# A third block pair peeled, the first bank copied ahead, embedding rows loaded sooner, the first two gate tiles in turn, and GpSimd's second-visit sums held, in a two-block network on one Trainium2 core

## The chip, the cores and the metric

The kernel is one program on 1 core of one Trainium2 chip. The metric is device time in microseconds (us), lower is better. TensorE is called PE, the vector engine DVE, the scalar engine ACT, GpSimd POOL, and the queue that issues DMAs SP.

## The reference

The program computes two transformer-like blocks one after the other on a sequence of 1024 tokens with 1024 channels, all in float32. The first (attention and a routed expert layer) isn't touched here. What matters is the second half of the second block:

```python
h = rms_norm(x, g_ffn_pre[l])
up = h @ w_up[l]
gate_h = causal_dwconv(up[..., :D_FF], ffn_conv_w[l], ffn_conv_b[l])
hid = jax.nn.gelu(gate_h) * up[..., D_FF:]
x = x + rms_norm(hid @ w_down[l], g_ffn_post[l])

ple_gate = jax.nn.sigmoid(rms_norm(x, g_ple_gate[l]) @ w_ple_gate[l])
ple = rms_norm(p[l].astype(x.dtype) @ w_ple_proj[l], g_ple_post[l])
x = x + ple_gate * ple
```

`D_FF` is 3072, `w_up` is 1024 x 6144, `w_down` 3072 x 1024, `w_ple_gate` 1024 x 1024, `w_ple_proj` 256 x 1024. `p` holds the embedding rows, 1024 x 256.

## The kernel before

Channels lie on the 128 partitions, so a tensor of 1024 channels is 8 rows of 128 x 1024 tokens. Every float32 product is made of three: each operand x is split into a high part (the value as fp32r) and a low part (x minus the high part), and PE adds high·high, high·low and low·high. Making highs is ACT's or POOL's work (`weight_high`, `down_high`, `x_high`, `split`), making lows is DVE's or POOL's (`weight_low`, `down_low`, `x_low`, `last_low`).

**The up projection** runs in block pairs (`pair`, 22 of them, the first peeled). A pair multiplies 256 columns of `w_up` (128 of the gate half, 128 of the other) in Strassen's manner: seven half-size products instead of eight, called parts 0 to 6 here. Each part is 12 matmuls of 512 columns (`part`). PE counts each finished part in the semaphore `u_used`. The parts of pair n write four PSUM halves, called banks (`UBANKS[n % 2]`), and parts 4, 5 and 6 add onto banks that must have been read before: part 4 waits for ACT's `first_copy` (`u_p1`), part 5 for DVE's `result_f` and part 6 for `result_22` (both `u_mid`). `result_e` is the sum ahead of `result_f`. Between those, DVE also runs `conv` (two taps over 1024 tokens), `second_half` (the product with `uu`), six `weight_low` for the next pair, and the sums `top_sum` or `bottom_sums` that go to memory. In the normal order DVE's `conv(n)` stands ahead of `result_e(n)`, since a pair's hidden row is finished during the next pair. In the second pair (n = 2) the order is written out: `result_e`, `result_f` and the third sum (written into `uf`, not `uu`) come ahead of `conv`, and ACT copies `uf` to `uu` later. The pairs from n = 4 on are a hardware loop.

**The down projection** is 12 visits (`visit(v)`) of seven parts each, with the same bank rules. Its right-hand side is a window of hidden sums that SP loads; for visit 0 the whole window is made first: ACT `x_first_high(0..6)`, DVE `x_first_low(0..6)`, each 128 x 2048. The semaphore `x_lo` counts the lows. POOL's `down_sums(m)` makes the four weight sums and the last low for visit m.

**The last visit and what follows.** After part 4 of visit 11 PE transposes the embedding rows (`PR`, loaded by SP), DVE and ACT split them, PE multiplies them with `w_ple_proj` (`embedded(0..7)`), and the norm n6 (of the down projection's result) is formed from the squares: `square_sum`, a product with a matrix of means (`add_mean`), `root` on ACT, Newton steps on DVE. Then DVE scales row after row, adds the residual and makes the low row `Bl` (`n7_lo`).

**The gate.** The first gate tile (`product` with `N0["pleg"]`) takes row j as soon as its low part is there, and after each row PE adds that row's squares into the mean of norm n7. `gate_raw(m)` (DVE) scales tile m with that norm's root and so frees the accumulator `acc[m % 2]`. After the third gate tile PE makes the mean of norm n8 (of the embeddings), whose root `R8` DVE needs in `scaled(m)` and `result(m)`; `turn(m)` on PE transposes result m for the output.

SP's queue is in order, and so is each engine's.

## Time and profile before

| | us |
|---|---|
| median of three runs | 3237.39 (3234.96 to 3240.34) |
| profiled execution, its own time | 3240.55 |
| profiled execution, span | 3238.8 |

| engine | busy, share of the span |
|---|---|
| PE | 94% |
| PE weight load | 75% |
| DVE | 76% |
| ACT | 48% |
| POOL | 29% |

The span is that of the instructions in the trace; 1.75 us lie around it. A share is an average over stages. In the trace the up projection's peeled pairs lie at 2408 to 2473 us, its loop until 2816, the last pair and the visits until 3085, the embeddings until 3114, the gate tiles until 3227.

### The profile page before, as it was taken

The page shows a single profiled execution, that of the slowest core. Times are in us where ns is not written, and L with a number is a line of the kernel's source. Part 1 is how long each engine was busy: PE and PEld are TensorE (multiplying, and loading weights), DVE is VectorE, ACT ScalarE, POOL GpSimd, SP SyncE. Part 2 cuts the span into 40 slices and gives each one's busy share as a digit, 9 for nine tenths or more (in the row PEclk, how much of TensorE's full clock was granted, in tenths as well). Part 3 has the DMA queues.
Part 4 walks back from the last instruction along what each step waited for, and adds up shares of the span by engine and source line. Part 5 has one row for each costly group of instructions (what it writes and reads, how often), then busy time and mean ns, then how long its engine had stood idle before and what let it go on. Part 6 is the DMA issues. An engine that isn't in the chain of part 4 may idle for free.

```text
span 3238.8 us, 45088 instructions
## 1 busy us (share of the span) xinstructions
PE 3052.0 (94%) x14741; PEld 2432.0 (75%) x14741; DVE 2470.0 (76%) x3225; ACT 1561.4 (48%) x2154; POOL 952.9 (29%) x523
## 2 busy tenths in 40 slices
PE   6999999888998699999969999999999999989998
PEld 5668776666787588888857888888767888878767
DVE  7788867787554899999966776633398888898876
ACT  4345433667312688888852166311263333444352
POOL 2223332000242111111103433345414444434322
PEclk8999999999999799999989999999999999999999
DMA  7213221341241999999973122133223332454412
GB/s 266 72 53 105 59 72 52 101 121 42 64 167 54 372 379 380 377 381 382 379 271 101 52 84 97 46 111 116 80 98 98 114 109 97 149 175 151 164 63 72
DMA packets 364514, 495.88 MB, mean 153 GB/s; under 512 B 35630, under 2 KB 226012, under 8 KB 364388
## 3 DMA queue, kind: packets, MB, share of 16 engines
q1 hardware_dynamic: 349588, 459.61, 41.5%
q10 hardware_dynamic: 5440, 17.86, 1.7%
q0 software_dynamic: 9360, 16.80, 1.4%
q8 instruction: 71, 1.16, 0.1%
q14 instruction: 55, 0.45, 0.0%
HBM read 424.93 MB, written 80.77 MB: 156 GB/s over the span
## 4 chain that ended last, share of the span: by engine, by line
PE 52%; DVE 7%; SPq 4%; DMA 2%; issue 2%; ACT 1%; POOL 0%; DVEq 0%; ACTq 0%; POOLq 0%
PE acc L449 6%; PE acc L451 6%; PE acc L450 6%; PE acc L2048 3%; PE acc L2049 3%; PE acc L2050 3%; PE acc L3540 2%; PE acc L3542 2%; PE acc L3541 2%; SPq L1951 1%; PE acc L2067 1%; PE acc L2069 1%; PE acc L2068 1%; PE Y L3540 1%; PE Y L3542 1%
## 5 line engine op out<-in xcount | busy, mean ns | idle before, releaser
L422 POOL TENSOR_TENSOR whi<-wraw,one 128x1024 fp32r<-128x1024 f32 (+1 forms) x129 | 244.4, 1894 | 1167.2 <-PE acc L451 881.1
L449 PE MATMUL acc<-Ah,whi 128*128 128x512 f32 x1344 | 533.9, 397 | 1.5 <-DVE Al L1547 0.9
L451 PE MATMUL acc<-Ah,wlo 128*128 128x512 f32 x1344 | 525.1, 391 | 0.0
L450 PE MATMUL acc<-Al,whi 128*128 128x512 f32 x1344 | 524.9, 391 | 0.0
L2161 DVE TENSOR_TENSOR mlo<-mraw,mhi 128x1024 fp32r<-128x1024 f32 x256 | 307.1, 1223 | 38.2 <-ACT mhi L2105 25.1
L424 POOL TENSOR_TENSOR wlo<-wraw,whi 128x1024 fp32r<-128x1024 f32 (+1 forms) x129 | 319.2, 2474 | 10.1
L449 PEld LDWEIGHTS acc<-Ah,whi 128*128 128x128 f32 x1344 | 252.7, 188 | 69.0 <-issue 15.3
L2105 ACT ACTIVATE mhi<-mraw 128x1024 fp32r<-128x1024 f32 x256 | 268.0, 1063 | 75.0 <-PE acc L2050 53.0
L450 PEld LDWEIGHTS acc<-Al,whi 128*128 128x128 f32 x1344 | 252.8, 188 | 55.1 <-issue 3.1
L451 PEld LDWEIGHTS acc<-Ah,wlo 128*128 128x128 f32 x1344 | 252.6, 188 | 54.3
L2048 PE MATMUL acc<-mhi,XTh 128*128 128x512 f32 x512 | 204.1, 399 | 3.5 <-DVE XTl L2156 3.5
L2050 PE MATMUL acc<-mhi,XTl 128*128 128x512 f32 x512 | 200.8, 392 | 0.0
L2049 PE MATMUL acc<-mlo,XTh 128*128 128x512 f32 x512 | 200.8, 392 | 0.0
L1997 POOL DMA_INDIRECT Xs<-h2rows,IDC x33 | 39.7, 1202 | 432.1 <-DVE IDC L2194 407.4
L449 PE MATMUL acc<-Bh,whi 128*128 128x512 f32 x384 | 152.8, 398 | 3.0 <-DVE Bl L737 3.0
L451 PE MATMUL acc<-Bh,wlo 128*128 128x512 f32 x384 | 149.5, 389 | 0.0
L2167 DVE TENSOR_TENSOR mlo<-mraw,mhi 128x1024 fp32r<-128x1024 f32 x128 | 148.2, 1219 | 0.4 <-ACT mhi L2111 0.2
L2111 ACT ACTIVATE mhi<-mraw 128x1024 fp32r<-128x1024 f32 x128 | 133.2, 1066 | 16.6 <-PE acc L2069 7.6
L450 PE MATMUL acc<-Bl,whi 128*128 128x512 f32 x320 | 124.6, 389 | 0.0
L1509 ACT ACTIVATE PT<-XX 128x512 f32<-128x512 f32 (+2 forms) x192 | 83.9, 488 | 69.9 <-PE XX L1373 69.5
L2048 PEld LDWEIGHTS acc<-mhi,XTh 128*128 128x128 f32 x512 | 96.9, 189 | 24.4 <-DVE XTl L2156 2.9
L1244 DVE TENSOR_SCALAR_CACHE_REDUCE junk<-SC,bs 128x384 bf16<-128x384 f32 (+3 forms) x128 | 112.3, 877 | 3.4
(819 smaller groups left out, 7425.3 us busy)
## 6 DMA issues: line engine op xcount, KB each, us to landing
mraw<-in_exp_w SPq DMA_DIRECT2D x512, 256.0 KB
mraw<-in_exp_w SPq DMA_DIRECT2D x128, 512.0 KB, 11.8
wraw<-in_w_in SPq DMA_DIRECT2D x72, 512.0 KB, 3.9
TT<-in_ada_w SPq DMA_DIRECT2D x32, 512.0 KB, 3.8
TT<-gates SPq DMA_DIRECT2D x32, 512.0 KB, 4.5
wraw<-in_w_up SPq DMA_DIRECT2D x44, 256.0 KB, 3.7
C<-in_w_up SPq DMA_DIRECT2D x44, 256.0 KB, 3.8
hidS<-TS SPq DMA_DIRECT2D x12, 768.0 KB, 4.3
```

Of the source, the lines that this page charges most:

```text
L422: ch(pool.tensor_tensor(hi[:, r, 0:k, 0:m], wraw[:, r, 0:k, 0:m], one[:, 0:1].unsqueeze(2).broadcast_to([P, k, m]), ALU.mult))
L424: pool.tensor_tensor(lo[:, r, 0:k, 0:m], wraw[:, r, 0:k, 0:m], hi[:, r, 0:k, 0:m].bitcast(F32), ALU.subtract).then_inc(w_lo, 1)
L449: pe.matmul(o, hi[:, hr, j, 0:m], ih[:, k0 + j, cols], start=(j == 0), stop=False)
L450: pe.matmul(o, hi[:, hr, j, 0:m], il[:, k0 + j, cols], start=False, stop=False)
L451: last = pe.matmul(o, lo[:, hr, j, 0:m], ih[:, k0 + j, cols], start=False, stop=(j == k - 1))
L2048: pe.matmul(o, XTh[:, k, :], mhi[:, k, cols], start=(k == 0), stop=False)
L2049: pe.matmul(o, XTh[:, k, :], mlo[:, k, cols], start=False, stop=False)
L2050: last = pe.matmul(o, XTl[:, k, :], mhi[:, k, cols], start=False, stop=(k == UPS - 1))
L2105: act.activation(mhi[:, q, :], mraw[:, q, :], ACT.Copy).then_inc(S("up_hi"), 1)
L2111: act.activation(mhi[:, UPS + j, :], mraw[:, UPS + j, :], ACT.Copy).then_inc(S("down_hi"), 1)
L2161: dve.tensor_tensor(mlo[:, q, :], mraw[:, q, :], mhi[:, q, :].bitcast(F32), ALU.subtract)\
L2167: dve.tensor_tensor(mlo[:, q, :], mraw[:, q, :], mhi[:, q, :].bitcast(F32), ALU.subtract)\
```

## The change

Five edits, each in another stretch:

1. The third pair (n = 3) takes the order of the second: DVE runs `early_pair` for n = 2 and n = 3, and ACT copies `uf` to `uu` there too.
2. In those two pairs ACT's `first_copy` stands ahead of `conv_first`.
3. DVE makes only `x_first_low(0..3)` ahead of visit 0, and 4 to 6 behind the first two additions of visit 0. POOL waits for all seven lows before it begins the sums of visit 1.
4. SP issues the two loads of the embedding rows ahead of those of `w_ple_proj` and of the first residual row.
5. PE runs the first and second gate tile in turn: from row 3 on, row j of tile 0, the mean of its squares, and then row j - 3 of tile 1. The mean of norm n8 moves from behind the third tile to behind row 3 of the fourth, and DVE reads the second tile (`gate_raw(1)`) ahead of the five sums of squares for n8 instead of between them.

```diff
 def _(pool):
...
         down_sums(VISIT0)
+        pool.wait_ge(S("x_lo"), 7)
         for v in range(1, VISITS):
             down_sums(VISIT0 + v)
...
 def _(act):
...
         def pair(n, p, land=None, stored=None, first=False):
+            if first:
+                first_copy(n, p)
             conv_first(act, n, 1 - p, stored)
-            first_copy(n, p)
+            if not first:
+                first_copy(n, p)
...
             if first:
-                act.wait_ge(S("u_mid"), 6 + 3)
-                act.wait_ge(S("second_row"), 2)
+                act.wait_ge(S("u_mid"), 3 * n + 3)
+                act.wait_ge(S("second_row"), n)
                 act.activation(uu[:, hi_tok], uf, ACT.Copy).then_inc(S("u_copied"), 1)
...
         pair(2, 0, 128, 64, True)
-        pair(3, 1, 128, 64)
+        pair(3, 1, 128, 64, True)
...
 def _(dve):
...
-        result_e(2, 0)
-        result_f(2, 0)
...
-        dve.wait_ge(S("u_copied"), 4)
-        pair(3, 1)
+        def early_pair(n, p):
+            result_e(n, p)
+            result_f(n, p)
+            dve.wait_ge(S("u_mid"), 3 * n + 2)
+            dve.wait_ge(S("u_used"), 7 * n + 4)
+            dve.tensor_tensor(uf, UBANKS[p][3], uf, ALU.add).then_inc(S("u_mid"), 1)
+            if n == 2:
+                bottom_rest()
+            conv(n, 1 - p)
+            weight_low(dve, n + 1, 0, 1 - p)
+            weight_low(dve, n + 1, 1, 1 - p)
+            second_half(n, 1 - p)
+            dve.sem_inc(S("second_row"), 1)
+            weight_low(dve, n + 1, 2, 1 - p)
+            weight_low(dve, n + 1, 3, 1 - p)
+            result_11(n, p)
+            weight_low(dve, n + 1, 4, 1 - p)
+            if p:
+                bottom_sums(hidden(1)[:, hi_tok])
+            else:
+                top_sum()
+            result_12(n, p)
+            weight_low(dve, n + 1, 5, 1 - p)
+            scaled_12()
+            result_21(n, p)
+            dve.wait_ge(S("u_copied"), n + 2)
+
+        early_pair(2, 0)
+        early_pair(3, 1)
...
         result_21(n, 0)
-        for i in range(1, 7):
+        for i in range(1, 4):
             x_first_low(i)
...
             add_to(e, b, False)
             dve.sem_inc(S("u_mid"), 1)
+            if v == 0:
+                for i in range(4, 7):
+                    x_first_low(i)
...
 def _(sp):
...
+        sp.wait_ge(S("u_used"), LAST + 1)
+        p_rows = A["p_2"][0, 0].rearrange("(b s p) n -> p b s n", p=P, s=2)
+        for r in range(2):
+            sp.dma_start(PR[:, :, r * 256:r * 256 + 256], p_rows[:, :, r, :]).then_inc(S("p_in"), 16)
         sp.wait_ge(S("u_lo"), 6 * (VISIT0 + VISITS - 1) + 6)
         sp.wait_ge(S("u_last_lo"), VISIT0 + VISITS)
...
         residual(7)
-        sp.wait_ge(S("u_used"), LAST + 1)
-        p_rows = A["p_2"][0, 0].rearrange("(b s p) n -> p b s n", p=P, s=2)
-        for r in range(2):
-            sp.dma_start(PR[:, :, r * 256:r * 256 + 256], p_rows[:, :, r, :]).then_inc(S("p_in"), 16)
...
 def _(pe):
...
         pe.wait_ge(S("n6_root_used"), 1)
-        product(pe, N0["pleg"], 0, Bh, Bl, free=take(0), ready=(S("n7_lo"), 0), after=square_mean)
-        for m in range(1, KD):
-            product(pe, N0["pleg"] + m, m % 2, Bh, Bl, free=take(m % 2))
-            if m == 2:
+        BEHIND = 3
+
+        def gate_rows(r, j):
+            for h in range(2):
+                o = acc[r][:, h * HALF:(h + 1) * HALF]
+                cols = slice(h * HALF, (h + 1) * HALF)
+                pe.matmul(o, whi[:, r, j, :], Bh[:, j, cols], start=(j == 0), stop=False)
+                pe.matmul(o, whi[:, r, j, :], Bl[:, j, cols], start=False, stop=False)
+                last = pe.matmul(o, wlo[:, r, j, :], Bh[:, j, cols], start=False, stop=(j == KD - 1))
+            if j == KD - 1:
+                last.then_inc(w_used, 1)
+
+        pe.wait_ge(w_lo, N0["pleg"] + 1)
+        pe.wait_ge(acc_free[0], take(0))
+        for j in range(KD):
+            pe.wait_ge(S("n7_lo"), j + 1)
+            gate_rows(0, j)
+            square_mean(j)
+            if j == BEHIND:
+                pe.wait_ge(w_lo, N0["pleg"] + 2)
+                pe.wait_ge(acc_free[1], take(1))
+            if j >= BEHIND:
+                gate_rows(1, j - BEHIND)
+        for j in range(KD - BEHIND, KD):
+            gate_rows(1, j)
+
+        def mean8(j):
+            if j == 3:
                 pe.wait_ge(S("n8_sum"), 1)
                 pe.wait_ge(S("n7_root_used"), 1)
                 add_mean(pe, S8, True, True, "n8_mean")
+
+        for m in range(2, KD):
+            product(pe, N0["pleg"] + m, m % 2, Bh, Bl, free=take(m % 2), after=mean8 if m == 3 else None)
             for t in TURNS[m]:
                 turn(t)
...
 def _(dve):
...
         gate_raw(0)
-        for p in (3, 4, 5):
-            square_sum(p)
         gate_raw(1)
-        for p in (6, 7):
+        for p in range(3, 8):
             square_sum(p)
         dve.sem_inc(S("n8_sum"), 1)
         gate_raw(2)
```

On DVE, at the start of the third pair, before (`C` and `acc` in the rows of `result_e` and `result_f`, `TT` with `ug` is `conv`, `UWL` is `weight_low`):

```order
L3219 TENSOR_TENSOR ug_196<-ug_196,TT_57 128x512
L3224 TENSOR_TENSOR uu_197<-Y,C_56 128x512
L3150 SCALAR_TENSOR_TENSOR TT_57<-ug_196,VEC_65,TT_57 128x1023
L3150 SCALAR_TENSOR_TENSOR TT_57<-ug_196,VEC_65,TT_57 128x1022
L2850 TENSOR_TENSOR UWL_187<-C_56,UWH_186 128x512
L3198 TENSOR_TENSOR C_56<-TT_57,acc0 128x512
L2850 TENSOR_TENSOR UWL_187<-US_188,UWH_186 128x512
L3156 TENSOR_TENSOR TT_57<-TT_57,uu_197 128x1024
L3203 TENSOR_TENSOR C_56<-acc1,C_56 128x512
```

and of the change:

```order
L3223 TENSOR_TENSOR ug_196<-ug_196,TT_57 128x512
L3228 TENSOR_TENSOR uu_197<-Y,C_56 128x512
L3202 TENSOR_TENSOR C_56<-TT_57,acc0 128x512
L3207 TENSOR_TENSOR C_56<-acc1,C_56 128x512
L3284 TENSOR_TENSOR C_56<-acc1,C_56 128x512
L3154 SCALAR_TENSOR_TENSOR TT_57<-ug_196,VEC_65,TT_57 128x1023
L3154 SCALAR_TENSOR_TENSOR TT_57<-ug_196,VEC_65,TT_57 128x1022
L2851 TENSOR_TENSOR UWL_187<-C_56,UWH_186 128x512
L2851 TENSOR_TENSOR UWL_187<-US_188,UWH_186 128x512
L3160 TENSOR_TENSOR TT_57<-TT_57,uu_197 128x1024
```

The three sums (two into `C`, then a third into `C` where it was `uu`) now stand ahead of the two rows of `conv`.

On DVE, between the last pair and visit 0, before (a low has the name of its window, `T2l`, `Al`, `T3l`, `T4l`; the row with `acc0` alone is visit 0's first addition, the copy into `TS` belongs to the last hidden row):

```order
L3311 TENSOR_TENSOR T3l_195<-T3l_195,T3h_194 128x2048
L3311 TENSOR_TENSOR Al_53<-Al_53,Ah_52 128x4x512 x2
L3311 TENSOR_TENSOR T4l_193<-T4l_193,T4h_192 128x2048
L3345 COPY TT_57<-acc0 128x512
L3347 TENSOR_TENSOR TT_57<-acc0,TT_57 128x512
L3150 SCALAR_TENSOR_TENSOR TT_57<-ug_196,VEC_65,TT_57 128x1023
L3150 SCALAR_TENSOR_TENSOR TT_57<-ug_196,VEC_65,TT_57 128x1022
L3380 COPY TS_200<-TT_57 128x512
L3345 COPY C_56<-acc1 128x512
```

and of the change:

```order
L3322 TENSOR_TENSOR T3l_195<-T3l_195,T3h_194 128x2048
L3356 COPY TT_57<-acc0 128x512
L3358 TENSOR_TENSOR TT_57<-acc0,TT_57 128x512
L3322 TENSOR_TENSOR Al_53<-Al_53,Ah_52 128x4x512 x2
L3322 TENSOR_TENSOR T4l_193<-T4l_193,T4h_192 128x2048
L3154 SCALAR_TENSOR_TENSOR TT_57<-ug_196,VEC_65,TT_57 128x1023
L3154 SCALAR_TENSOR_TENSOR TT_57<-ug_196,VEC_65,TT_57 128x1022
L3394 COPY TS_200<-TT_57 128x512
L3356 COPY C_56<-acc1 128x512
```

The first two additions of the visit moved ahead of three lows; `conv` and the first addition to `C` stay behind all lows.

On PE, around row 3 of the first gate tile (`acc0` is the first tile, `acc1` the second, `Y` the mean), before:

```order
L449 MATMUL acc0<-Bh_54,whi_50 128x512
L450 MATMUL acc0<-Bl_55,whi_50 128x512
L451 MATMUL acc0<-Bh_54,wlo_51 128x512
L669 MATMUL Y<-TT_57,meanD_61 128x512 x2
L449 MATMUL acc0<-Bh_54,whi_50 128x512
```

and of the change:

```order
L3714 MATMUL acc0<-Bh_54,whi_50 128x512
L3715 MATMUL acc0<-Bl_55,whi_50 128x512
L3716 MATMUL acc0<-Bh_54,wlo_51 128x512
L669 MATMUL Y<-TT_57,meanD_61 128x512 x2
L3714 MATMUL acc1<-Bh_54,whi_50 128x512
L3715 MATMUL acc1<-Bl_55,whi_50 128x512
L3716 MATMUL acc1<-Bh_54,wlo_51 128x512
L3714 MATMUL acc1<-Bh_54,whi_50 128x512
L3715 MATMUL acc1<-Bl_55,whi_50 128x512
L3716 MATMUL acc1<-Bh_54,wlo_51 128x512
L3714 MATMUL acc0<-Bh_54,whi_50 128x512
```

Behind each mean, row j - 3 of the second tile now stands ahead of the first tile's next row.

## Rows read from the trace of the kernel before

**Rows 1.** The page, part 1: busy time, share of the span, instructions.
```profile
PE 3052.0 (94%) x14741; PEld 2432.0 (75%) x14741; DVE 2470.0 (76%) x3225; ACT 1561.4 (48%) x2154; POOL 952.9 (29%) x523
```

**Rows 2.** The waits of PE over the span: us in total, times, longest.
```profile
PE acc L3627 <- issue: 7.0, 2, 6.4
...
PE acc L449 <- DVE Bl L737: 3.0, 5, 1.0
...
PE acc L3540 <- ACT TT L2970: 1.1, 1, 1.1
```

**Rows 3.** Busy time by engine, third block pair; PEclk is the granted clock.
```profile
2446.00:2473.00 27.00, 21.66 (x88) 17.07 (x87) 23.91 (x29) 9.26 (x15) 7.89 (x5) 0.94 0.41 121
```

**Rows 4.** Timeline of PE, third and fourth pair: start us, us, idle before, releaser.
```profile
2465.69 0.50 PE L3540 MATMUL acc<-Ah,UWH 128*128 128x512 f32 x1 [4.20 <-DVE C L3203]
...
2470.15 0.39 PE L3540 MATMUL acc<-T4h,UWH 128*128 128x512 f32 x1
...
2486.49 0.39 PE L3540 MATMUL Y<-Ah,UWH 128*128 128x512 f32 x1
```

**Rows 5.** Timeline of DVE, second and third pair.
```profile
2441.41 2.60 DVE L3150 SCALAR_TENSOR_TENSOR TT<-ug,VEC,TT 128x1023 f32<-128x1023 f32 x2 [0.16 <-DVE TS L3169]
...
2456.75 0.69 DVE L3224 TENSOR_TENSOR uu<-Y,C 128x512 f32<-128x512 f32 x1 [0.15 <-DVE ug L3219]
...
2464.95 0.69 DVE L3203 TENSOR_TENSOR C<-acc,C 128x512 f32<-128x512 f32 x1
```

**Rows 6.** Timeline of PE, first visit of the down projection.
```profile
2855.77 0.77 PE L3627 MATMUL acc<-Ah,UWH 128*128 128x512 f32 x1 [6.44 <-issue]
...
2860.67 0.47 PE L3627 MATMUL acc<-Ah,UWH 128*128 128x512 f32 x1 [0.53 <-issue]
```

**Rows 7.** Timeline of DVE, last pair and first visit.
```profile
2817.70 3.52 DVE L3150 SCALAR_TENSOR_TENSOR TT<-ug,VEC,TT 128x1023 f32<-128x1023 f32 x2 [0.46 <-ACT TT L2857]
...
2842.87 2.29 DVE L3311 TENSOR_TENSOR T3l<-T3l,T3h 128x2048 fp32r<-128x2048 f32 x1
...
2851.67 3.34 DVE L3311 TENSOR_TENSOR T4l<-T4l,T4h 128x2048 fp32r<-128x2048 f32 x1
...
2856.61 2.60 DVE L3150 SCALAR_TENSOR_TENSOR TT<-ug,VEC,TT 128x1023 f32<-128x1023 f32 x2 [0.15 <-DVE TT L3347]
...
2859.82 0.69 DVE L3345 COPY C<-acc 128x512 f32<-128x512 f32 x1
```

**Rows 8.** Timeline of SP, PE and DVE, last visit.
```profile
3066.41 1.14 SPq L3527 DMA_DIRECT2D PL<-in_p  x2
...
3074.92 3.68 PE L3636 MATMUL acc<-ident,PL 128*128 128x128 f32 x16 [4.52 <-DMA PL<-in_p]
...
3082.39 0.69 DVE L3347 TENSOR_TENSOR C<-Y,C 128x512 f32<-128x512 f32 x1 [2.29 <-PE Y L3629]
...
3093.93 0.94 PE L669 MATMUL Y<-TT,meanD 128*128 128x512 f32 x1 [2.26 <-DVEq L3444]
```

**Rows 9.** Timeline of PE and DVE, gate tiles (rows in order of time).
```profile
3124.99 0.50 PE L449 MATMUL acc<-Bh,whi 128*128 128x512 f32 x1 [0.51 <-DVE Bl L737]
...
3139.45 0.79 PE L449 MATMUL acc<-Bh,whi 128*128 128x512 f32 x1
...
3142.55 0.79 PE L449 MATMUL acc<-Bh,whi 128*128 128x512 f32 x1
...
3149.63 1.23 DVE L3799 TENSOR_TENSOR TT<-acc,TT 128x1024 f32<-128x1024 f32 x1 [0.16 <-DVE TT L686]
...
3153.88 0.39 PE L449 MATMUL acc<-Bh,whi 128*128 128x512 f32 x1
...
3164.76 1.88 PE L669 MATMUL Y<-BG,meanD 128*128 128x512 f32 x4
...
3185.92 1.22 DVE L3799 TENSOR_TENSOR TT<-acc,TT 128x1024 f32<-128x1024 f32 x1
...
3202.66 1.06 PE L3669 MATMUL XX<-ident,C 128*128 128x128 f32 x8 [1.53 <-ACTq L3767]
```

18 lines of the change are left out of this document (removed).

## The prediction

> **What bounds the kernel now.** I read the page first: PE is busy for 94% of the span [rows 1], so only places where PE stands still can pay. The waits of PE show where those are in the stretches of this change [rows 2]: two waits at the first visit of the down projection (7.0 us), five for `Bl` in the first gate tile (3.0), one for ACT's copy (1.1). The timelines add a wait of 4.20 for DVE in the third pair [rows 4], 4.52 for the embedding rows and 2.26 ahead of the n6 mean [rows 8], and 1.53 ahead of a turn [rows 9]. The reader should see that each stands in another stretch, and that the granted clock sinks behind the longer ones: in the third pair it averages 0.94 [rows 3]. A part is 12 matmuls, and the third gate tile, 48 matmuls, lasts from 3153.88 to 3164.76 = 10.88 [rows 9], so a part costs 2.72 at 2.4 GHz. The part that starts at 2465.69, behind the 4.20 wait, ends at 2470.15 = 4.46 [rows 4]. A low spell (1.2 GHz) thus costs 1.74 wherever PE has work in it. Five edits, so five questions: is the wait gone, or does it come back a step later?
>
> **Edit 1 and 2, the third pair.** PE reaches part 5 of pair 4 at 2486.49 [rows 4], five parts of 2.72 behind its start, so pair 4 starts at 2472.9. Pair 3 holds 1.13 and 4.20 of waiting [rows 2, 4], 1.74 of low clock, and some 0.4 in which matmuls behind a wait come wider apart: 7.5. Without these PE enters pair 4 at 2465.4 and wants `result_f(4)` for part 5, 13.6 later, at 2479.0. Will DVE have it? DVE's last addition of pair 2 starts at 2456.75 and ends at 2457.44 [rows 5]. Now three additions follow, 0.7 each and a little spacing, and `conv(3)` starts at 2459.7. In the peeled pair 2 DVE took from 2441.41 to 2456.75 = 15.34 from `conv` to the start of its last addition [rows 5]. Pair 3 has `bottom_sums` for `top_sum`, two additions more, 1.44. Its last addition so starts at 2459.7 + 15.3 + 1.4 = 2476.5. From there a pair in the normal order needs 2464.95 + 0.69 - 2456.75 = 8.89 to the end of `result_f` [rows 5]: 2485.4. PE wants it at 2479.0 and waits 6.4 in all, first for `first_copy(4)`, which in pair 4 again stands behind `conv_first`. Before, PE reached this same part at 2486.49 without a wait [rows 4]. The stall is not removed, it moves one pair on: DVE is some ten us late here and works as long on a pair as PE. Gain 1.1. The low spell that before fell into the third pair now falls into pair 4, behind this reference point: +1.74. I take **+0.7**. Lower bound -2.5 (no low spell, the two extra additions hidden). Upper bound +3.8: the additions and taps of DVE that read two SBUF tiles stretch beside POOL's work, `conv` from 2.60 to 3.52 [rows 5, 7], and three to four such stretches fit. ACT's earlier copy in pair 2 meets a `result_e` that DVE isn't yet ready for: 0, and hidden by DVE's own queue.
>
> **Edit 3, the first visit.** Before, PE stands 6.44 ahead of part 4 until 2855.77, since the first addition of the visit is behind seven lows, and 0.53 ahead of part 5, which starts at 2860.67 [rows 6]. The last lows take 3.34 each beside POOL's sums, against 2.29 alone [rows 7]. Now: the fourth low starts at 2842.87 and takes 2.2 to the next instruction, two additions 0.8 each end at 2846.6, the fifth low at 2848.9. PE wants part 4 at 2855.77 - 6.44 = 2849.3: the wait is gone, with 0.4 to spare. The other two lows end at 2853.3, as POOL waits. But part 5 needs the first addition into `C`, and `conv` and a copy stand between: from the start of `conv` to its end, 2859.82 + 0.69 - 2856.61 = 3.90 [rows 7], gives 2857.3. PE is at part 5 at 2852.0, so 5.3 of waiting come back there. And POOL, released by the seventh low, starts exactly as `conv` does. Its cost by the nearest row: `conv` took 3.52 beside POOL's sums at 2817.70 and 2.60 at 2856.61, where POOL had just finished [rows 7], +0.92, and the copy waits for the second sum, some 1.2: 2859.4, or 1.3 sooner than before. The low spell fell before in part 4 and was half covered by the 0.53 wait; now it falls in part 5, at most +1.74. I take half, **-0.4**. Bounds -3.4 (no collision, no low spell) and +0.5. Behind POOL's wait queue the weight sums of visit 1, for which ACT's highs wait; they end near 2860, PE enters visit 1 two parts after 2859.4: covered by those parts, and by up to 3 us exposed if not.
> The Trainium skill, SBUF — State Buffer, Who interferes with whom, says the port pair of DVE and GpSimd is an exclusive lock, so that the second one blocks for the whole instruction, and that a DVE instruction with two SBUF inputs falls under it. The rows agree (2.29 against 3.34). By that rule the collision at 2853.3 is certain and the sum is as above; read as mere sharing, it would be 2857.3 and the edit worth 2.1 more.
>
> **Edit 4, the embedding rows.** The loads were issued at 3066.41 and the transposes began at 3074.92 [rows 8], 8.5 later, with the loads of `w_ple_proj` and of a residual row just ahead of them. PE was ready for them at 3074.92 - 4.52 = 3070.4, behind part 4; part 0 was done four parts earlier, at 3059.5. There they leave now, and even at 8.5 land at 3068. That wait is gone, and the transposes run at the full clock. Does the chain shorten as much? No: DVE's addition at 3082.39 waited 2.29 for PE [rows 8]; now PE is early and DVE, with its squares and three additions, bounds: -2.1 for all that follows, the embeddings' splits and squares up to the mean. The mean ran in a low spell behind 2.26 of idleness: its first matmul shows 0.94 [rows 8]. At the full clock a mean costs 3.10 - 1.36 = 1.74 (the step at 3139.45 less a row's six matmuls, below), at the low one up to twice that; I take -1.2, if the low spell stays in the two embedding products ahead, which have about 2 to spare. PE now idles some 6 us there. **-3.3**, bounds -4.0 and -1.0. Ahead of the moved loads nothing is delayed: those of `w_ple_proj` wait for the last low of the weights, which comes later.
>
> **Edit 5, the gate tiles.** Row 7 of the first tile and its mean take 3142.55 - 3139.45 = 3.10; rows 3 to 6 waited for `Bl` [rows 9]. A row of the second tile is 10.88 / 8 = 1.36. From row 3, at 3124.99 as before, each step takes 4.46, more than DVE needs for a row (3.9): row 7 starts at 3142.8, its mean ends at 3145.9, 3.4 later than before. Both tiles are done at 3145.9 + 4 x 1.36 = 3151.4, 2.5 sooner than 3153.88. But the third tile needs `acc[0]`, freed by `gate_raw(0)`, which hangs on that mean: it started at 3149.63, ends 8.3 after the mean's end [rows 9], now 3154.2. So PE gains nothing: the third tile starts 0.4 late, behind 2.8 of idleness. Then the n8 mean: from 3164.76 to behind row 3 of the fourth tile, 3154.3 + 10.88 + 5.44 = 3170.6, 5.9 later. DVE's chain from this mean to the start of `gate_raw(3)` is 3185.92 - 3164.76 = 21.16 [rows 9] and holds nothing but root, `scaled` and `result`; it frees `acc[1]` for the sixth tile, which now waits to some 3193. And `gate_raw(4)`, later in the same queue, is what lets ACT copy the first output row, for which PE waited 1.53 already until 3202.66 [rows 9], so no slack remains. POOL's splits stretch a different part of this chain and give back 1 to 2. **+4.5**, bounds -2.5 (the mean's lateness is slack) and +7.6 (carried in full, plus one low spell). I choose near the upper end because the row at 3202.66 shows a wait.
>
> **Sum.** +0.7 - 0.4 - 3.3 + 4.5 = +1.5, against the profiled execution's 3240.55 (span 3238.8 and 1.75 around it): 3242.05. This execution lies 3.16 above the median 3237.39, so the forecast is **3238.9**.
>
> **Rivals.** First, the peeled pair works: DVE catches up and pair 4 doesn't wait. Then PE keeps the 7.5 by which pair 4 starts sooner: 3238.9 - 0.7 - 7.5 = 3230.7. Against it: DVE would have to be 6.4 faster than its own rows. Chance 0.08. Second, the late n8 mean has slack and the turn of tiles gives its 2.5: 3238.9 - 7.0 = 3231.9. For it: DVE idles before the mean. Against it: the 1.53 wait. Chance 0.13. Third, on the other side, the same mean is carried in full, 5.9, and both new idle times of PE (2.8 ahead of the third tile, over 3 ahead of the sixth) bring a low spell of 1.74 each: edit 5 costs 9.4 to 9.8, 3244.0. It decides as soon as the sixth tile starts after 3195 in the old count. Chance 0.22. My forecast 0.55; the rest 0.02.
>
> **From this to the numbers.** Measured against 3237.39, 0.2% is 6.5 us, about what a measurement of this kernel can tell from no change. The two faster cases lie at that edge, so 0.16 faster; the slower case too, with the forecast's upper tail 0.22; same 0.62. The range takes in both sides and the unknown lock and clock costs: 3229 to 3248; the forecast's own is 3233 to 3244.
>
> **What would show it.** In the profile after: no wait in the third pair, but PE waiting about 5 to 7 in pair 4 for ACT's copy and DVE's `result_f`; no wait at part 4 of visit 0, some 7 at part 5, `conv` above 3 us there; no wait on the load of the rows, the first embedding product behind DVE's `pTl`; the third gate tile idle 2 to 3 us behind `gate_raw(0)`, the sixth waiting 3 or more. The forecast is wrong if DVE's time per pair differs beside POOL, or if the sixth tile starts on time.

## The result and the profile after

| us, median | before | after |
|---|---|---|
| 12 runs each | 3237.06 (3232.20 to 3241.23) | 3242.43 (3238.69 to 3246.22) |
| profiled execution, its own time | 3240.55 | 3244.42 |
| profiled execution, span | 3238.8 | 3242.7 |

The ratio is 1.0018, with an interval of 1.0010 to 1.0026: 5.8 us slower, between 3.2 and 8.4 (the medians differ by 5.4). The loss is clear of no change, and it lies just under the 0.2% that the prediction set as its bound.

The page of the kernel after, part 1, answers to [rows 1]:

```profile
PE 3055.6 (94%) x14741; PEld 2436.5 (75%) x14741; DVE 2461.0 (76%) x3225; ACT 1560.4 (48%) x2155; POOL 947.8 (29%) x523
```

No engine's share moved. ACT has one more instruction, its second copy of `uf`. The waits of PE in the kernel after (us in total, times, longest) show what became of those of [rows 2]:

```profile
PE acc L3641 <- issue: 6.9, 1, 6.9
...
PE acc L3694 <- DVEq L3435: 5.6, 1, 5.6
PE acc L449 <- DVEq L3841: 5.5, 2, 3.1
...
PE XX L3554 <- ACT C L2971: 2.9, 1, 2.9
...
PE Y L3554 <- DVE C L3207: 2.2, 1, 2.2
...
PE acc L3714 <- DVE Bl L737: 1.6, 2, 1.1
```

In this order: part 5 of visit 0; the first embedding product; the third and the sixth gate tile; parts 4 and 5 of the fourth block pair; rows 2 and 3 of the first gate tile. Of the two waits at visit 0 one is left, ahead of another part, that for ACT's copy has moved a pair on and grown from 1.1, and of the five for `Bl` two are left.

The two traces differ by stretch like this (us, from the start of a PE instruction to the start of another; kernels named e... are told below):

| stretch | before | after | after - before | predicted |
|---|---|---|---|---|
| first pair of the peeled ones to the fifth pair (edits 1, 2) | 83.72 | 85.08 | +1.36 | +0.7 |
| first visit to last visit (edit 3) | 220.49 | 220.87 | +0.38 | -0.4 |
| last visit to first gate tile (edit 4) | 57.14 | 52.99 | -4.15 | -3.3 |
| first gate tile to last turn (edit 5) | 119.06 | 124.82 | +5.76 | +4.5 |

With +0.50 that the trace of after already has when the first of these pairs starts, ahead of every edit, and 0.1 of rounding and rest, this is the 3.9 between the spans.

**The block pairs.** Window of busy time by engine in the kernel after (PE, PEld, DVE, ACT, POOL, then the granted clock, DMA share, GB/s), the third pair and the fourth:

```profile
2446.00:2473.00 27.00, 27.00 (x121) 22.37 (x120) 22.35 (x25) 10.43 (x18) 11.14 (x7) 1.00 0.37 105
2473.00:2500.00 27.00, 21.87 (x82) 17.11 (x81) 21.82 (x25) 8.89 (x13) 10.22 (x8) 0.87 0.45 135
```

Against [rows 3] the third pair is full: 27.00 of 27.00 busy at a clock of 1.00. The next 27 us are now busy for 21.87, about as the third pair was, at 0.87 where it had 0.94. The timeline of PE there (start, us, instruction, idle before and releaser) answers to [rows 4]:

```profile
2479.76 0.50 PE L3554 MATMUL XX<-Ah,UWH 128*128 128x512 f32 x1 [2.89 <-ACT C L2971]
...
2486.60 0.50 PE L3554 MATMUL Y<-Ah,UWH 128*128 128x512 f32 x1 [2.24 <-DVE C L3207]
```

And that of DVE, which answers to [rows 5]:

```profile
2458.86 0.69 DVE L3207 TENSOR_TENSOR C<-acc,C 128x512 f32<-128x512 f32 x1
2459.58 0.69 DVE L3284 TENSOR_TENSOR C<-acc,C 128x512 f32<-128x512 f32 x1
2460.19 2.59 DVE L3154 SCALAR_TENSOR_TENSOR TT<-ug,VEC,TT 128x1023 f32<-128x1023 f32 x2
...
2485.86 0.69 DVE L3207 TENSOR_TENSOR C<-Y,C 128x512 f32<-128x512 f32 x1 [0.23 <-DVE TT L3160]
```

The additions run ahead of `conv(3)`, which starts at 2460.19, and `result_f(4)` ends at 2486.55; 2459.7 and 2485.4 had been worked out.

**The first visit.** The timeline of PE in the kernel after answers to [rows 6]:

```profile
2850.21 0.47 PE L3641 MATMUL acc<-Ah,UWH 128*128 128x512 f32 x1
...
2860.15 0.77 PE L3641 MATMUL acc<-Ah,UWH 128*128 128x512 f32 x1 [6.94 <-issue]
```

That of DVE answers to [rows 7]:

```profile
2852.18 2.29 DVE L3322 TENSOR_TENSOR T4l<-T4l,T4h 128x2048 fp32r<-128x2048 f32 x1
2854.39 3.48 DVE L3154 SCALAR_TENSOR_TENSOR TT<-ug,VEC,TT 128x1023 f32<-128x1023 f32 x2
2858.01 1.26 DVE L3394 COPY TS<-TT 128x512 f32<-128x512 f32 x1
2859.30 0.69 DVE L3356 COPY C<-acc 128x512 f32<-128x512 f32 x1
```

And the first of POOL's sums for visit 1 stands beside it:

```profile
2854.55 2.24 POOL L2745 TENSOR_TENSOR US<-draw 128x512 f32<-128x512 f32 x1 [14.93 <-DVE T4l L3322]
```

Part 4 starts with no wait, part 5 with 6.94. The seventh low takes 2.29 (3.34 before), and the stretching has gone from the lows to the taps of `conv`, 3.48, which start while POOL does. The whole 30 us around it have a clock of 0.83 in their window:

```profile
2850.00:2880.00 30.00, 23.06 (x89) 18.37 (x88) 25.99 (x29) 10.03 (x19) 12.80 (x8) 0.83 0.30 98
```

**The last visit.** The timelines of SP, DVE and PE answer to [rows 8]. SP's queue of the kernel after:

```profile
3061.78 1.10 SPq L3531 DMA_DIRECT2D PL<-in_p  x2
```

DVE of the kernel after, its addition of the last visit:

```profile
3081.93 0.69 DVE L3358 TENSOR_TENSOR C<-Y,C 128x512 f32<-128x512 f32 x1 [0.15 <-DVE TT L3366]
```

PE of the kernel after, the transposes, the first embedding product and the mean:

```profile
3072.47 1.91 PE L3650 MATMUL acc<-ident,PL 128*128 128x128 f32 x16
...
3085.47 0.80 PE L3694 MATMUL acc<-pTh,whi 128*128 128x512 f32 x1 [5.63 <-DVEq L3435]
...
3093.77 1.88 PE L669 MATMUL Y<-TT,meanD 128*128 128x512 f32 x4
```

The rows' transposes take 1.91 instead of 3.68 and wait for nothing, DVE's addition no longer waits for PE (0.15 behind its own work), and the mean follows the embedding products without idleness.

**The gate.** Both timelines answer to [rows 9]. PE of the kernel after:

```profile
3142.65 1.88 PE L669 MATMUL Y<-TT,meanD 128*128 128x512 f32 x4
...
3152.46 0.52 PE L449 MATMUL acc<-Bh,whi 128*128 128x512 f32 x1 [2.45 <-DVEq L3841]
...
3170.51 1.88 PE L669 MATMUL Y<-BG,meanD 128*128 128x512 f32 x4
...
3194.16 0.77 PE L449 MATMUL acc<-Bh,whi 128*128 128x512 f32 x1 [3.09 <-DVEq L3841]
...
3236.68 1.09 PE L3683 MATMUL Y<-ident,C 128*128 128x128 f32 x8 [3.51 <-DVEq L3851]
```

DVE of the kernel after, the starts of `gate_raw(0)` and `gate_raw(3)`:

```profile
3151.03 1.23 DVE L3840 TENSOR_TENSOR TT<-acc,TT 128x1024 f32<-128x1024 f32 x1 [0.16 <-DVE TT L686]
...
3192.73 1.22 DVE L3840 TENSOR_TENSOR TT<-acc,TT 128x1024 f32<-128x1024 f32 x1
```

From row 4 of the first tile on PE no longer waits for `Bl`; it waits 2.45 for `gate_raw(0)` and 3.09 for `gate_raw(3)`. The n8 mean starts 58.65 behind the first tile (3170.51 - 3111.86; before 3164.76 - 3113.77 = 50.99), 7.66 later. The last turn behind the n8 mean: 3236.68 - 3170.51 = 66.17. From the mean to the start of `gate_raw(3)` it is 3192.73 - 3170.51 = 22.22, where it was 21.16.

DVE's last scaled tile, `gate_raw(7)`, waits for PE's last product in both kernels, before:

```profile
3227.68 1.23 DVE L3799 TENSOR_TENSOR TT<-acc,TT 128x1024 f32<-128x1024 f32 x1 [5.31 <-PE acc L451]
```

and after:

```profile
3231.53 1.22 DVE L3840 TENSOR_TENSOR TT<-acc,TT 128x1024 f32<-128x1024 f32 x1 [5.30 <-PE acc L451]
```

### The profile page after: what moved, and what is told of

Its sections match the earlier page's. It is cut to its first block, busy times and chain, and to the rows that moved or that the text cites. A ratio compares the mean times of both kernels' runs of the same rounds, so it can differ in the third digit from the quotient of the medians.

```text
span 3242.7 us, 45090 instructions
## 1 busy us (share of the span) xinstructions
PE 3055.6 (94%) x14741; PEld 2436.5 (75%) x14741; DVE 2461.0 (76%) x3225; ACT 1560.4 (48%) x2155; POOL 947.8 (29%) x523
## 4 chain that ended last, share of the span: by engine, by line
PE 52%; DVE 7%; SPq 2%; DMA 2%; issue 2%; ACT 1%; POOL 0%; DVEq 0%; ACTq 0%; POOLq 0%
PE acc L449 6%; PE acc L451 6%; PE acc L450 6%; PE acc L2048 3%; PE acc L2049 3%; PE acc L2050 3%; PE acc L3555 2%; PE acc L3554 2%; PE acc L3556 2%; DMA mraw<-in_exp_w 1%; PE acc L2067 1%; PE acc L2069 1%; PE acc L2068 1%; PE Y L3554 1%; PE Y L3556 1%
## 5 line engine op out<-in xcount | busy, mean ns | idle before, releaser
L449 PE MATMUL acc<-Bh,whi 128*128 128x512 f32 x352 | 139.8, 397 | 5.5 <-DVEq L3841 5.5
L451 PE MATMUL acc<-Bh,wlo 128*128 128x512 f32 x352 | 138.2, 393 | 0.0
L450 PE MATMUL acc<-Bl,whi 128*128 128x512 f32 x288 | 113.3, 393 | 0.0
```

Source lines behind the costliest of these rows:

```text
L449: pe.matmul(o, hi[:, hr, j, 0:m], ih[:, k0 + j, cols], start=(j == 0), stop=False)
L450: pe.matmul(o, hi[:, hr, j, 0:m], il[:, k0 + j, cols], start=False, stop=False)
L451: last = pe.matmul(o, lo[:, hr, j, 0:m], ih[:, k0 + j, cols], start=False, stop=(j == k - 1))
```

## The experiments

All ratios are to the kernel before on the same chip; "before" in each row is its median there.

| kernel | median | before | ratio | interval |
|---|---|---|---|---|
| e1_gate_only | 3244.29 | 3236.77 | 1.0019 | 1.0009 to 1.0029 |
| e2_rows_only | 3236.18 | 3236.77 | 0.9997 | 0.9988 to 1.0006 |
| e3_mean_back | 3237.03 | 3236.77 | 1.0005 | 0.9996 to 1.0014 |
| e4_pair_back | 3239.70 | 3236.77 | 1.0013 | 1.0004 to 1.0022 |
| e5_down_only | 3238.33 | 3237.42 | 1.0007 | 0.9998 to 1.0016 |
| e6_no_hold | 3243.99 | 3237.42 | 1.0021 | 1.0012 to 1.0031 |
| e7_c_first | 3241.24 | 3237.42 | 1.0009 | 1.0000 to 1.0018 |
| e8_half_rows | 3233.76 | 3237.42 | 0.9992 | 0.9983 to 1.0001 |
| e9_mean_late | 3241.64 | 3237.24 | 1.0011 | 1.0002 to 1.0020 |
| e10_peel_only | 3238.27 | 3237.24 | 0.9998 | 0.9989 to 1.0007 |
| e11_rows_half | 3232.76 | 3237.24 | 0.9988 | 0.9979 to 0.9997 |
| e12_rows_half_c | 3234.10 | 3237.24 | 0.9989 | 0.9980 to 0.9999 |

An interval is some 3 us to each side, so most single edits can't be told from no change by time alone. The traces give each stretch by itself (us, same ends as in the table above, plus where the sixth gate tile starts behind the first):

| kernel | pairs | visit 0 to 1 | last visit to gate | sixth gate tile | gate to last turn |
|---|---|---|---|---|---|
| before | 83.72 | 30.09 | 57.14 | 76.18 | 119.06 |
| after | 85.08 | 30.47 | 52.99 | 82.30 | 124.82 |
| e1 | 83.61 | 29.51 | 57.14 | 80.46 | 124.10 |
| e2 | 83.63 | 29.34 | 53.18 | 76.35 | 119.24 |
| e3 | 85.11 | 29.07 | 53.43 | 76.86 | 119.73 |
| e4 | 84.25 | 29.63 | 53.30 | 80.72 | 123.23 |
| e5 | 83.71 | 29.55 | 53.38 | 76.41 | 119.29 |
| e6 | 84.84 | 32.92 | 52.99 | 82.30 | 124.82 |
| e7 | 84.89 | 21.94 | 53.88 | 82.29 | 124.82 |
| e8 | 84.87 | 30.08 | 52.59 | 74.30 | 117.18 |
| e9 | 84.22 | 29.52 | 57.90 | 80.09 | 123.84 |
| e10 | 85.13 | 29.74 | 56.13 | 76.35 | 119.21 |
| e11 | 84.81 | 30.13 | 52.62 | 74.38 | 117.26 |
| e12 | 83.71 | 21.97 | 53.69 | 74.40 | 117.28 |

### Edit 5 alone

The kernel before with the two first gate tiles in turn, the late n8 mean and DVE's new order there.

```diff
-        product(pe, N0["pleg"], 0, Bh, Bl, free=take(0), ready=(S("n7_lo"), 0), after=square_mean)
...
+            gate_rows(0, j)
+            square_mean(j)
...
+                gate_rows(1, j - BEHIND)
...
-            if m == 2:
...
+            product(pe, N0["pleg"] + m, m % 2, Bh, Bl, free=take(m % 2), after=mean8 if m == 3 else None)
```

> The kernel before with edit 5 alone (two gate tiles in turn, the n8 mean behind row 3 of the fourth tile, the second tile read ahead of the sums of squares). My account: the loss of the whole change sits here. Third gate tile starts within 0.3 us of before's place in its stretch although both tiles are done some 4 us sooner, the sixth tile starts 5 to 6 us late, total +4.5 to +6. Rival (the loss is spread, or comes from the up projection): at most +2.

The gate stretch is 124.10, +5.0, and the time 1.0019. The other stretches are within the scatter that the table shows. Alone this edit is as slow as the whole change (1.0018), so it carries the loss; what the other four give or cost together, time can't tell.

### Edit 4 alone

```diff
+            sp.dma_start(PR[:, :, r * 256:r * 256 + 256], p_rows[:, :, r, :]).then_inc(S("p_in"), 16)
         sp.wait_ge(S("u_lo"), 6 * (VISIT0 + VISITS - 1) + 6)
         sp.wait_ge(S("u_last_lo"), VISIT0 + VISITS)
...
-            sp.dma_start(PR[:, :, r * 256:r * 256 + 256], p_rows[:, :, r, :]).then_inc(S("p_in"), 16)
```

> The kernel before with edit 4 alone (embedding rows loaded ahead). My account: the wait of 4.5 us on the load goes, DVE then bounds, so the n6 mean starts 2.1 to 2.4 sooner and the rest 3.3 to 3.6: -3 to -3.6. Rival (the wait was worth its length): -4.5 to -6. Rival (hidden anyway): 0.

The stretch from the last visit to the gate is 53.18, -3.96, but the time is 0.9997, -3.9 to +1.9 us in its interval. The section on why the prediction was right says what that leaves.

### The late n8 mean: taken back, and alone

Kernel after, mean behind the third tile again:

```diff
-        def mean8(j):
-            if j == 3:
+        for m in range(2, KD):
+            product(pe, N0["pleg"] + m, m % 2, Bh, Bl, free=take(m % 2))
+            if m == 2:
...
                 add_mean(pe, S8, True, True, "n8_mean")
-
-        for m in range(2, KD):
-            product(pe, N0["pleg"] + m, m % 2, Bh, Bl, free=take(m % 2), after=mean8 if m == 3 else None)
```

> The changed kernel with one part of edit 5 undone: the n8 mean stands behind the third gate tile again; DVE's order stays as changed. The five sums of squares are done at 3161.2 in the trace of the change, the third tile at 3163.3, so the mean has nothing to wait for. If the late mean is what costs: sixth tile waits less than 1 us, total -4.5 to -6 against the changed kernel. If the turn itself (the later n7 mean) costs: less than -1.

The opposite edit, in the kernel before: the mean moved behind row 3 of the fourth tile and nothing else:

```diff
-        for m in range(1, KD):
-            product(pe, N0["pleg"] + m, m % 2, Bh, Bl, free=take(m % 2))
-            if m == 2:
+
+        def mean8(j):
+            if j == 3:
...
                 add_mean(pe, S8, True, True, "n8_mean")
+
+        for m in range(1, KD):
+            product(pe, N0["pleg"] + m, m % 2, Bh, Bl, free=take(m % 2), after=mean8 if m == 3 else None)
```

> The kernel before with one thing changed: the n8 mean stands behind row 3 of the fourth gate tile (it stood behind the third tile); the tiles are not taken in turn and DVE's order is the old one. If the mean's place alone makes the loss of edit 5: the mean starts 5.4 later, the sixth tile 4 to 6 later, from the first gate tile to the last turn 123 to 125 us instead of 119.1, total +4 to +6. Rival (the loss needs the turn too): under +1.5.

The first is back at 1.0005 with 119.73 in the gate, the second goes to 1.0011 with 123.84. So in the traces the mean's place alone makes +4.8 of the +5.8, and taking it back undoes 5.1. The sixth tile of e9 starts 3.9 late (80.09 against 76.18), a little under the 4 to 6 that were expected. PE of e3_mean_back in the gate:

```profile
3150.32 0.47 PE L449 MATMUL acc<-Bh,whi 128*128 128x512 f32 x1 [2.45 <-DVEq L3839]
...
3161.30 1.88 PE L669 MATMUL Y<-BG,meanD 128*128 128x512 f32 x4
...
3229.37 1.09 PE L3683 MATMUL Y<-ident,C 128*128 128x128 f32 x8 [3.51 <-DVEq L3849]
```

PE of e9_mean_late:

```profile
3168.67 1.88 PE L669 MATMUL Y<-BG,meanD 128*128 128x512 f32 x4
...
3192.31 0.77 PE L449 MATMUL acc<-Bh,whi 128*128 128x512 f32 x1 [3.09 <-DVEq L3803]
```

The reader is to see two things. The 2.45 ahead of the third tile is still in e3, whose gate is within 0.7 of the one before, so that wait by itself is not what costs. And the 3.09 ahead of the sixth tile comes with the late mean alone, in e9 as in after. From the mean to the last turn it is 68.07 in e3 (3229.37 - 3161.30) and was 68.07 before (3232.83 - 3164.76): what follows the mean is the same there, so its start fixes the end.

With the late mean the distance is shorter, 66.17 in after and 67.40 in e9. The way from the mean to the end goes over both engines: the mean lets DVE's chain run to `gate_raw(3)`, that frees the accumulator of the sixth tile, and from there PE's last tiles lead to the `gate_raw(7)` that waits for them (5.31 before, 5.30 after). Before, the sixth tile did not wait: it started 76.18 - 50.99 = 25.19 behind the mean, at 3189.95, and `gate_raw(3)` had ended at 3187.14. So the chain had 2.8 of slack there, which the late mean uses up; in after the sixth tile starts 82.30 - 58.65 = 23.65 behind the mean, as soon as `gate_raw(3)` has ended.

### Half rows: the turn without delaying the n7 mean

Kernel after, mean back behind the third tile, and each step from row 3 on takes only half a row of the second tile (three matmuls):

```diff
+            if BEHIND <= j < KD - 1:
+                gate_half(1, *second.pop(0))
+        for j, h in second:
+            gate_half(1, j, h)
```

> The changed kernel with the n8 mean behind the third tile and, from row 3 to 6, only half a row of the second tile (3 matmuls, 0.68 us) in each of the first tile's waits of 0.5 to 0.9 us. If the turn gained nothing because it made the n7 mean 3 us late, this one keeps the mean on time: third tile starts 2 to 3 us sooner than in the kernel with the mean moved back, gate stretch 116.5 to 118 instead of 119.7. Rival (the accumulator's release by the first scaled tile bounds it anyway): within 0.7 of that kernel.

PE of e8_half_rows:

```profile
3157.20 1.88 PE L669 MATMUL Y<-BG,meanD 128*128 128x512 f32 x4
...
3225.28 1.97 PE L3683 MATMUL Y<-ident,C 128*128 128x128 f32 x8 [3.51 <-DVEq L3850]
```

The third tile now starts 38.22 behind the first, with no wait (before 40.11, after 40.61), the gate takes 117.18, and the mean to the last turn is 68.08 again. Here the turn gives the 1.9 that whole rows lose by pushing the n7 mean, and `gate_raw(0)` behind it, 3.3 us back. As expected the stretch lies between 116.5 and 118, and the rival, within 0.7 of e3, did not come. In time it is 0.9992 (0.9983 to 1.0001) with the other four edits in it.

### The third pair in the old order

Kernel after, with pair 3 as in the kernel before (pair 2 keeps its earlier copy).

```diff
-        pair(3, 1, 128, 64, True)
+        pair(3, 1, 128, 64)
...
-        early_pair(3, 1)
+        pair(3, 1)
```

> The changed kernel with the third pair in the normal order again (the second pair keeps ACT's copy ahead). My account (the stall only moves one pair on and gets longer by DVE's collisions with POOL): -1 to -1.5 against the changed kernel, PE waits in the third pair again as before. Rival (the peel takes the stall away): +5 to +7.

The wait is back in pair 3, here in PE's timeline of e4_pair_back, and none stands in pair 4:

```profile
2462.34 0.79 PE L3554 MATMUL acc<-Ah,UWH 128*128 128x512 f32 x1 [4.18 <-DVE C L3207]
```

84.25 against 85.08: the peeling costs 0.8 there. The third pair starts 38.08 us behind the first in this kernel as in every other, so ACT's earlier copy in the second pair changes nothing. The time, 1.0013 against 1.0018, can't tell it.

### Edits 1 and 2 alone

The kernel before with both edits to the pairs:

```diff
+            if first:
+                first_copy(n, p)
             conv_first(act, n, 1 - p, stored)
-            first_copy(n, p)
+            if not first:
+                first_copy(n, p)
...
-        pair(3, 1)
+        early_pair(2, 0)
+        early_pair(3, 1)
...
-        pair(3, 1, 128, 64)
+        pair(3, 1, 128, 64, True)
```

> The kernel before with edits 1 and 2 alone (third pair peeled, ACT's copy ahead in both peeled pairs). My account: the waits of 1.1 and 4.2 us of the third pair come back in the fourth as some 2.9 and 2.3, and from the first to the fifth pair 84.3 to 85.3 us pass instead of 83.7; total within +1.5. Rival (the peel pays, and other edits ate it): 76 to 78 us, total -6 or more.

PE of e10_peel_only:

```profile
2481.20 0.51 PE L3550 MATMUL XX<-Ah,UWH 128*128 128x512 f32 x1 [2.95 <-ACT C L2970]
...
2488.05 0.52 PE L3550 MATMUL Y<-Ah,UWH 128*128 128x512 f32 x1 [2.24 <-DVE C L3206]
```

The same two waits in pair 4 as in the kernel after, 85.13 in the stretch, 0.9998 in time. The rival's 76 to 78 us did not come.

### Edit 3 alone, and without POOL's wait

The kernel before with lows 4 to 6 behind the first two additions of visit 0, and POOL held:

```diff
-        for i in range(1, 7):
+        for i in range(1, 4):
             x_first_low(i)
...
+                for i in range(4, 7):
+                    x_first_low(i)
...
+        pool.wait_ge(S("x_lo"), 7)
```

> The kernel before with edit 3 alone (three of the seven lows behind the visit's first two additions, POOL held until all seven are done). My account: the wait ahead of part 4 of visit 0 goes and comes back ahead of part 5, where DVE's taps now run beside POOL's sums; from the start of visit 0 to the start of visit 1 within 1 us of before, total within 0.05%. Rival (the hold pays): -2 to -4.

It takes 29.55 from visit 0 to visit 1, against 30.09 in the trace of before, and 1.0007 in time. What POOL's wait is worth, from the kernel after without it:

```diff
         down_sums(VISIT0)
-        pool.wait_ge(S("x_lo"), 7)
```

> The changed kernel without POOL's wait for the seven lows. By the lock account POOL's sums now fall on the last lows (3.3 us each instead of 2.3) and not on the taps: the last low ends some 3 us later, the taps take 2.6 instead of 3.6, part 5 starts 1 to 2 us later than in the changed kernel, and part 4 may wait. Rival (the hold costs, since visit 1's sums come late): visit 1 starts sooner.

DVE of e6_no_hold:

```profile
2845.12 5.59 DVE L3321 TENSOR_TENSOR Al<-Al,Ah 128x2048 fp32r<-128x2048 f32 x2 [0.15 <-DVE TT L3357]
2850.64 3.35 DVE L3321 TENSOR_TENSOR T4l<-T4l,T4h 128x2048 fp32r<-128x2048 f32 x1
2853.91 4.48 DVE L3153 SCALAR_TENSOR_TENSOR TT<-ug,VEC,TT 128x1023 f32<-128x1023 f32 x2
```

Its PE at part 5:

```profile
2859.84 0.77 PE L3640 MATMUL acc<-Ah,UWH 128*128 128x512 f32 x1 [9.29 <-DVEq L3396]
```

Without the hold the lows take 2.8 to 3.35 again and the two taps 4.48 instead of 3.48; the wait at part 5 grows from 6.94 to 9.29, the visit from 30.47 to 32.92. The hold is worth 2.45 in the trace. In time (1.0021 against 1.0018) it isn't resolved. Expected were taps of 2.6 and a part 5 that comes 1 to 2 later. That missed: POOL's sums, begun sooner, lie beside the lows and still beside the taps, and part 5 starts 24.49 behind the visit's first part, where the five kernels with the hold and the taps in their old place (after, e3, e4, e5, e8) have 22.14 or 22.15.

### The first additions into C ahead of the taps

Kernel after, in visit 0 both additions of parts 2 and 3 into `C` and the first weight low of visit 1 ahead of `conv` and the copy, the seventh low behind the additions:

```diff
             if v == 0:
...
+                add_to(c22, c, first)
...
+                add_to(c22, d, False)
...
+                x_first_low(6)
+                down_low(n + 1, 0)
+                conv(UP_PAIRS - 1, 0)
...
-                conv(UP_PAIRS - 1, 0)
...
-            add_to(c22, c, first)
```

> The changed kernel with DVE's order in visit 0 carried through: both additions to the second output quarter, and the first weight low of visit 1, stand ahead of the taps and the copy too. If the taps ahead of the first addition to C are what PE waits for at part 5, the wait of 6.9 us falls under 2 and visit 1 starts 5 to 9 us sooner in its stretch: total -5 to -8 against the changed kernel. Rival (ACT's highs, behind the gelu that waits for the taps, or POOL's held sums take over): visit 1 waits at its first parts and the total gains under 2.

The wait at part 5 is gone, visit 1 starts 8.5 us sooner (21.94 against 30.47), and PE of e7_c_first then stands here:

```profile
2862.67 0.80 PE L3649 MATMUL XX<-Ah,UWH 128*128 128x512 f32 x1 [3.64 <-DVE Al L3328]
```

`Al` is `x_low` of visit 1, behind ACT's high, behind the gelu, behind the taps that were moved back. From visit 0 to the last visit it is 218.96 against 220.87: 1.9 of the 8.5 stay, in time 1.0009 against 1.0018. The expected 5 to 8 did not come; the rival, under 2, did.

### Two versions built from the findings

The kernel before with edit 4, the half rows (with DVE's order of edit 5), and the n8 mean behind the third tile; its pairs and its visits are those of before:

```diff
+            if BEHIND <= j < KD - 1:
+                gate_half(1, *second.pop(0))
...
+            sp.dma_start(PR[:, :, r * 256:r * 256 + 256], p_rows[:, :, r, :]).then_inc(S("p_in"), 16)
```

> The kernel before with the embedding rows loaded ahead and the gate tiles in turn by half rows, n8 mean behind the third tile; pairs and visit 0 as before. From the stretches of the runs so far: -3.4 to -4 for the rows, -1.9 for the half rows, total -4 to -6 against before. Rival (these gains belong to clock spells that fell well): -1 to -2.

0.9988 (0.9979 to 0.9997), 3232.76: 4.5 us below the kernel before by the medians, 3.9 by the ratio, and some 10 below the kernel after. That is at the small end of the expected -4 to -6, and the interval (-6.8 to -1.0 us) just reaches the rival's -1 to -2. Its window over the first tiles behind the turn, columns as above:

```profile
3150.00:3190.00 40.00, 40.00 (x182) 32.65 (x182) 35.11 (x22) 7.71 (x7) 15.85 (x7) 1.00 0.14 40
```

The stretch in which the kernel after has both new waits is full here, at a clock of 1.00; that of the kernel after:

```profile
3150.00:3197.00 47.00, 41.12 (x172) 32.96 (x172) 33.03 (x22) 7.71 (x7) 20.69 (x8) 0.93 0.13 38
```

The same with edit 3 and the additions ahead of the taps:

```diff
+        pool.wait_ge(S("x_lo"), 7)
...
+                add_to(c22, d, False)
...
+                conv(UP_PAIRS - 1, 0)
```

> The same, with the lows of visit 0 split and both additions to the second output quarter and the first weight low ahead of the taps. In the earlier run with this order visit 1 started 8.5 sooner but lost 6.6 in its own first parts, so -1.5 to -2.5 against the kernel with half rows: total -6 to -8 against before. Rival (visit 1's wait takes all): equal to it.

0.9989: no better than e11_rows_half, where -1.5 to -2.5 more were expected, so the reordering of the first visit pays nothing that time can show.

## Why the prediction was right in the main, and where it missed

It said 3238.9, no change that can be measured, by stalls that move instead of going. Measured were 3242.43 and 1.0018. The direction and the places are right, and the median lies within the 3233 to 3244 of the forecast's own case. The size is short by 3.5 us, the loss was clear of no change after all, and 3242.43 is nearer to the third rival's 3244.0 than to the forecast. Step by step, where the other kernels serve as repeats of a stretch:

**Edits 1 and 2, forecast +0.7: right in mechanism.** The stall moved one pair on, to the two releasers named, with 2.89 + 2.24 = 5.1 of waiting where 6.4 was forecast; a low spell between the two waits filled the rest. The six kernels with both edits average 84.99 (after, e3, e6, e7, e8, e10), the seven with neither 83.92, and each of the six lies above each of the seven: +1.1. In the kernel after a second low spell stands behind part 5, where the kernel before had one in all. Rival one, the peeled pair works, is refuted by e10_peel_only.

**Edit 3, forecast -0.4: a wash.** The wait at part 4 went and came back at part 5, 6.94 where some 7 was said, and the taps took 3.48 where over 3 was said. From the visit's first part, part 5 starts at 22.15 (before 2860.67 - 2836.14 = 24.53). The five kernels with edit 3 as it stands (after, e3, e4, e5, e8) all have 22.14 or 22.15 there, the six with the old order (before, e1, e2, e9, e10, e11) 23.9 on average: 1.7 gained, where 1.3 was forecast. Behind part 5 it is lost again, since the low spell now falls there: 7.6 to the start of visit 1 on average, where the old order has 5.8. So from visit 0 to visit 1 it is 29.76 against 29.72. The mis-sized term is that spell. The prediction called it half covered before and put +0.9 for it. In the kernel before, PE still had 0.53 to wait behind it, so it was covered whole, and now it is paid whole, +1.8.

The Trainium skill, SBUF — State Buffer, section Who interferes with whom, says that the port pair which DVE and GpSimd share is an exclusive lock, and that a DVE instruction with two SBUF inputs contends with a GpSimd instruction that reads SBUF. This case's rows agree: the lows go from 2.29 to 3.35 and the two taps from 2.60 to 3.48 and 4.48 as POOL's sums run beside them. By e6_no_hold it depends on when the sums are released how much of both they meet.

**Edit 4, forecast -3.3: right in the traces, unproven in time.** Nine kernels with the early rows average 53.19 from the last visit to the gate, five without 56.34: -3.15. But one of the five, e5_down_only, has 53.38 with the late rows and a wait of 3.49 for them:

```profile
3073.27 3.20 PE L3640 MATMUL acc<-ident,PL 128*128 128x128 f32 x16 [3.49 <-DMA PL<-in_p]
```

There the rows landed 1.0 sooner than in the kernel before, and the clock was up again when the n6 mean ran. So part of the gain is where the clock sinks in one execution, and the timed runs of e2_rows_only give -1 (-3.9 to +1.9). How much of the 3.15 an average run keeps stays open.

**Edit 5, forecast +4.5: the step that missed.** Its parts ahead of the n8 mean were right: the third tile 0.4 late (0.5 measured), behind 2.8 of idleness (2.45), the n7 mean 3.4 late (3.3). Behind it the sixth tile waits for `gate_raw(3)` as said, but from 3194.16 + 1.91 = 3196.07 on in the old count, 1.91 being what the first tile starts sooner, and not from some 3193. Two terms are mis-sized:

- The n8 mean, forecast 5.9 late, is 7.66 late: 0.5 from the third tile, 5.44 from the four rows ahead of it, and 1.73 from a low spell behind the 2.45 wait (third to fifth tile 25.26, before 23.53). The prediction had that spell in the third rival only.
- DVE's chain from the mean to `gate_raw(3)`, taken over as 21.16, is 22.22: in it three rows are stretched now, to 2.80, 3.31 and 2.68, and before it was two, to 2.80 and 3.30.

That 1.90 of the 7.66 are given back (68.07 - 66.17) fits the forecast's "1 to 2", but by luck: it was to come from POOL's splits stretching another part of this chain, and the chain got longer. What gave them back is slack in PE's old order: 1.54 come from that ahead of the sixth tile (25.19 - 23.65), and the rest from behind it, where the wait of 1.53 for a turn is gone and a second low spell stands in its place.

The second rival, slack for the mean, is refuted by e9_mean_late: 5.45 late there, 4.78 at the end. Of the third rival the sign, a sixth tile after 3195, and both low spells came true. Its price, 9.4 to 9.8, did not, as slack gave part back and the second spell stands where a wait of 1.53 stood. That spell isn't free, though. In the kernel after, the clock behind the sixth tile is 0.87, in e1_gate_only 0.73:

```profile
3194.00:3206.00 12.00, 11.85 (x46) 9.73 (x47) 10.02 (x8) 2.84 (x3) 0.91 (x1) 0.87 0.00 1
```

```profile
3193.00:3205.00 12.00, 11.44 (x38) 9.32 (x39) 9.97 (x9) 2.43 (x3) 1.32 (x1) 0.73 0.00 1
```

and from the sixth tile to the last turn the first has 42.52, the second 43.64. The first spell isn't in every execution either. Behind the same wait of 2.45 the third tile runs at a lower clock in the kernel after and at the full one in e1_gate_only:

```profile
3150.00:3165.00 15.00, 12.55 (x49) 10.25 (x49) 10.41 (x8) 0.00 (x0) 4.90 (x2) 0.89 0.16 47
```

```profile
3150.00:3165.00 15.00, 12.55 (x56) 10.09 (x55) 11.74 (x10) 0.00 (x0) 5.21 (x3) 1.00 0.23 68
```

In e1_gate_only and e4_pair_back, without the first spell, the mean is 5.84 and 6.10 late, close to the 5.9 of the forecast, and the edit costs 5.0 and 4.2. Five kernels with this gate order (after, e6, e7, e1, e4) average 124.36, four with the old (before, e2, e5, e10) 119.20: +5.2.

**The sum.** By these averages 1.1 + 0.0 - 3.15 + 5.2 = +3.1, by the single pair of profiles +3.9, by the timed runs +5.8 (3.2 to 8.4). The forecast's +1.5 is short of the first by 0.4, 0.4, 0.2 and 0.7, all on the same side. The profiles' +3.9 is small partly because the profiled execution of before lies 3.5 above its median of 12 runs and that of after 2.0 above its own. What else is between +3.1 and +5.8 no run explains; the likeliest place is edit 4, whose timed gain is smaller than its traced one.

## What to carry to other kernels

Find the instruction whose start fixes the end of a stage by subtracting it from the end in several kernels: here 68.05 to 68.08 us from the n8 mean to the last turn, in all kernels that have the mean behind the third tile, whatever their order ahead of it. Where the mean itself was moved, the distance fell to between 66.1 and 67.4, so the constant tells what a delay ahead of it costs, and only about what its own move does. An edit that fills PE's idle slots ahead of that instruction pays (half rows, 1.9), one that delays it costs nearly in full (4.78 of 5.45 in e9), however busy PE becomes. And price a removed stall by what the waiting engine asks for next: each wait that was removed here came back as another within one pair, part or tile, and only that of the embedding rows came back cheaper.
